# A two-block transformer kernel on one core: the first block's attention units in pairs

## The chip, the cores and the metric

The kernel runs on one core of a Trainium2 chip. The metric is device time in microseconds (us), smaller is better. A profiled execution comes with a trace of every instruction; its own time and the median of the runs without a profile are both given below.

## The reference, cut to what matters

Two transformer blocks run one after the other on 512 tokens of width 1024. The change is in the attention of the first block, which projects the normed tokens and mixes three branches:

- A, dilated attention: 4 heads in three groups of dilation 1, 4 and 16. The group of dilation 1 is banded over blocks of 128 tokens (each block looks at itself and the one before). The kernel computes the two dilated groups together, by residues ("D").
- B, sliding-window attention with 8 query heads over 2 key heads and a sink logit per head, in blocks of 128 as well.
- C, stick-breaking attention, 4 heads.

```python
def banded_attention(q, k, v, bias, mask):          # per head, block of 128 queries
    ...
    logits = jnp.einsum('nkgbqd,nkbsd->nkgbqs', qb, kw, ...) * SCALE
    logits = jnp.where(mask, logits + bias[:, :, None], -jnp.inf)
    m = jnp.max(logits, axis=-1)
    p = jnp.exp(logits - m[..., None])
    l = jnp.sum(p, axis=-1)
    num = jnp.einsum('nkgbqs,nkbsd->nkgbqd', p, vw.astype(jnp.float32))
...
    merged = g[:, :, 0] * (o_a @ w_br_a) + g[:, :, 1] * (o_b @ w_br_b) + g[:, :, 2] * (o_c @ w_br_c)
    return merged @ w_out
```

The FFN of the first block and the whole second block follow; nothing of them is changed.

## The kernel before, in words

**Jobs.** The projection of the first block is a list of 62 jobs (`jobs1`), one per slot p. A job is one 128-column weight tile against all 512 tokens: 8 contraction tiles, each as three matmuls (high by high, high by low, low by high parts of the operands), so 24 matmuls of 128x512. Jobs 0 to 29 make query, key and value tiles, 30 to 41 gates, 42 to 45 are branch products, then gates and branches alternate. On TensorE (PE) a slot is written out by hand: the first half of the job (`job_half(p, 0)`, 12 matmuls), work of the attention, the second half, more work of the attention.

**Weights of a job.** SP loads the tile into `w_raw`, two buffers, as soon as DVE has split the job two before. ScalarE (ACT) makes the high part (`split_hi`, L825), VectorE (DVE) the low part (`split_lo`, L1554), both for job p+2 in their slot p. After a job DVE copies its result out of PSUM (`evict1`, L1676); a gate goes through ACT's `gate_tanh` (L990).

**Attention units.** There are 16 units (`units1`): 4 blocks of A (0 to 3), 4 residues of D (4 to 7), and 8 of B (8 to 15: two groups of heads, 4 blocks each; units 8 to 15 are those from `NAD` on). A unit is four heads of one block. The first block of A and of each group of B sees one key block ("narrow", units 0, 8, 12), all others two ("wide"). A unit n goes through these steps:

1. PE `products` (L2843, L2847) in mid-slot: query by key, contraction of 64 rows, into PSUM banks 3s and 3s+1, s = n % 2.
2. DVE `logits` (L1695 scale and bias, L1701 row maxima), ACT `exps` (L901, four heads).
3. One slot later PE `turn` (L2866, 4 or 8 transposes of 128x128) in mid-slot, into banks of the same s; ACT `turned` (L910) copies them to `probT`.
4. PE `values` (L2878) at the end of that slot, into bank 3s. For A and D ACT copies the result out (`row_out`, L919); for B DVE scales it (`row_factors` L1717, `b_out` L1723).
5. For B, one slot later, PE `b_turn` (L2902, two output transposes) at the end of the slot, into bank 2 or 5 of the other s, and ACT `b_back` (L940) in its following slot, which counts `tb1_read` up.

Before the change each slot holds one unit's products: slots 8 to 11 for A, 25 to 28 for D, 31 to 38 for B. So a slot in the middle of such a run has the transposes of unit n-1 straight ahead of the products of unit n, and the values of n-1 at its end.

**Around it.** C's four heads have slots of their own between 12 and 25 (`c_products`, `c_sums`, `c_values`). Value tiles are transposed at the end of the slots in `slot_vt`. A and D are joined by `permute` (slot 30), `joint_max`, `joint_near`, `joint_far` on DVE (slots 31 to 33) and `a_turn` (L2896, slots of `slot_ta`) with ACT's `a_back` (L933). From slot 37 on ACT makes the high parts of the branch outputs (`o_upper`, L984, `slot_o`).

**Order.** Every engine works through its own list in program order, and each list is a loop over p. What sets the order is the sequence of the calls in that loop: on ACT it is v_copy, b_back, a_back, perm_back, turned, exps, joint_scales, c_upper, split_hi, c_weights, c_exps, gate_tanh, row_out, c_out, o_upper. Engines wait for each other by semaphores; PE's `set_free` makes products wait until the banks that they overwrite have been read:

```python
            def set_free(p, rows, c):
                wait(pe, vt_read, sum(q < p for q in slot_vt))
                wait(pe, tb1_read, sum(q < p for q in slot_tb1))
                ...
                wait(pe, oa_read, min(rows, NAD))
                wait(pe, ob_read, rows - NAD)
```

Of the kernel before, what the change touches and what calls it, by code (L numbers as in the profile page):

```python
# [116 lines left out]
def program(nc, x_d, meta_d, stream_d, params_d, const1_d, const2_d, bias_lhs_d, bias_rhs_d, scratch, out_d):  # L117
    ctx = ExitStack()
    with ctx:
# [180 lines left out]
        tb1_done, tb1_read = sem("tb1_done"), sem("tb1_read")  # L300
# [39 lines left out]
        def wait(eng, s, value):  # L340

            if not (isinstance(value, int) and value <= 0):
                eng.wait_ge(s, value)
# [33 lines left out]
        def following(half, s):  # L377
# [13 lines left out]
                 + [job for m in range(4, KT) for job in [("gate", m, n) for n in range(3)] + [("branch", m)]])  # L391
        N_JOBS1 = len(jobs1)
        ring1 = [p for p, job in enumerate(jobs1) if job[0] != "branch"]
        slot_p1 = {p: n for n, p in enumerate(list(range(8, 12)) + list(range(25, 29)) + list(range(31, 39)))}
        slot_t1 = {p + 1: n for p, n in slot_p1.items()}
        slot_tb1 = {p + 2: n for p, n in slot_p1.items() if n >= NAD}
        slot_c = {12 + 3 * c: c for c in range(C_HEADS)}
        slot_cum = {p + 2: c for p, c in slot_c.items()}
        slot_rest = {p + 3: c for p, c in slot_c.items()}
        slot_cv = {p + 4: c for p, c in slot_c.items()}  # L400
        SLOT_PERM, SLOT_JOINT = 30, 32
        slot_ta = {35: (0, 4), 36: (1, 1)}
        slot_vt = {4: (AV, 0), 5: (AV + 1, 1), 7: (CV, 2), 10: (CV + 1, 5), 13: (AV + 2, 5), 16: (AV + 3, 2),
                   19: (AV + 4, 5), 22: (AV + 5, 2), 25: (BV, 5)}
        turned_tiles = [t for t, _ in slot_vt.values()]
        slot_o = {37: [0], 38: [1], 39: [2], 40: [3, 7], 41: [6, 4, 5]}
# [413 lines left out]
        def _(act):  # L820
# [75 lines left out]
            def exps(n):  # L896
                s, w = n % 2, width1(n)
                act.wait_ge(l_done, n + 1)
                for pos, k, _, _ in heads1():
                    row = logit[:, s, pos * w:(pos + 1) * w]  # L900
                    last = nc.scalar.activation(row, row, ACT.Exp, bias=neg_max1(n)[:, k:k + 1], accum_out=row_sum1(n, k))  # L901
                last.then_inc(p_done, 1)

            def turned(n):

                s = n % 2
                for j, blocks in enumerate(t_batches(n)):
                    act.wait_ge(t_done, batch_at[n] + j + 1)
                    first, k = blocks[0][1], len(blocks)
                    last = nc.scalar.activation(probT[:, s, first:first + k, :],  # L910
                                                ps[:, t_bank(s, j), 0:k * P].rearrange("p (a n) -> p a n", n=P), ACT.Copy)
                last.then_inc(t_read, 1)

            def row_out(n):

                kind, _, b = units1[n]
                act.wait_ge(o_done, n + 1)
                dst = oa_n[:, b, :, :] if kind == "A" else od_r[:, b, :, 0:HD]
                nc.scalar.activation(dst, ps[:, 3 * (n % 2), 0:4 * HD].rearrange("p (h d) -> p h d", d=HD), ACT.Copy  # L919
                                     ).then_inc(oa_read, 1)  # L920
# [15 lines left out]
            def b_back(n):  # L936

                _, u, b = units1[n]
                act.wait_ge(tb1_done, n - NAD + 1)
                nc.scalar.activation(xT[:, 2 + 2 * u:4 + 2 * u, P * b:P * (b + 1)][:, :, ::-1],  # L940
                                     ps[:, tb1_bank(n), 0:2 * P].rearrange("p (c n) -> p c n", n=P), ACT.Copy).then_inc(tb1_read, 1)
# [57 lines left out]
            for p in range(2, N_JOBS1):  # L999
                if p - 1 in slot_vt:  # L1000
                    v_copy(p - 1)
                if p - 1 in slot_tb1:
                    b_back(slot_tb1[p - 1])
                if p - 1 in slot_ta:
                    a_back(p - 1)
                if p - 1 == SLOT_PERM:
                    perm_back()
                if p in slot_t1:
                    turned(slot_t1[p])
                if p in slot_p1:  # L1010
                    exps(slot_p1[p])
                if p == SLOT_JOINT:
                    joint_scales()
                if p in slot_cum:
                    c_upper(slot_cum[p])
                split_hi(*following(p // 2, p % 2))
                if p in slot_rest:
                    c_weights(slot_rest[p])
                if p in slot_c:
                    c_exps(slot_c[p])  # L1020
                if jobs1[p][0] == "gate":
                    gate_tanh(p)
                if slot_t1.get(p, N1) < NAD:
                    row_out(slot_t1[p])
                if p in slot_cv:
                    c_out(slot_cv[p])
                for t in slot_o.get(p, []):
                    o_upper(t)
                if jobs1[p][0] == "branch":
                    merged_upper(jobs1[p][1])  # L1030
# [517 lines left out]
        def _(dve):  # L1548
# [165 lines left out]
            def row_factors(n):  # L1714
                s = n % 2
                dve.wait_ge(p_done, n + 1)
                V.reciprocal(stat[:, 24 + 4 * s:28 + 4 * s], stat[:, 16 + 4 * s:20 + 4 * s])  # L1717

            def b_out(n):
                s = n % 2  # L1720
                dve.drain()
                dve.wait_ge(o_done, n + 1)
                V.tensor_tensor(ob[:, s, :].rearrange("p (k d) -> p k d", d=HD), ps[:, 3 * s, 0:4 * HD].rearrange("p (k d) -> p k d", d=HD),  # L1723
                                stat[:, 24 + 4 * s:28 + 4 * s].unsqueeze(2).broadcast_to([P, 4, HD]), ALU.mult
                                ).then_inc(ob_read, 1)
# [79 lines left out]
            for p in range(2, N_JOBS1):  # L1805
                if p in slot_rest:
                    c_rest(slot_rest[p])
                if p in slot_cum:
                    c_soft(slot_cum[p])
                if p in slot_p1:  # L1810
                    logits(slot_p1[p])
                if p in slot_c:
                    c_logits(slot_c[p])
                if jobs1[p][0] != "branch":
                    evict1(p)
                else:
                    merge(p)
                if slot_p1.get(p, 0) >= NAD:
                    row_factors(slot_p1[p])
                split_lo(*following(p // 2, p % 2))  # L1820
                if slot_t1.get(p, 0) >= NAD:
                    b_out(slot_t1[p])
                if p == SLOT_JOINT - 1:
                    joint_max()
                if p == SLOT_JOINT:
                    joint_near()
                if p == SLOT_JOINT + 1:
                    joint_far()
                for t in slot_o.get(p, []):
                    o_lower(t)  # L1830
                if jobs1[p][0] == "branch":
                    merged_lower(jobs1[p][1])
# [811 lines left out]
        def _(pe):  # L2644
# [178 lines left out]
            def set_free(p, rows, c):  # L2823

                wait(pe, vt_read, sum(q < p for q in slot_vt))
                wait(pe, tb1_read, sum(q < p for q in slot_tb1))
                wait(pe, ta_read, sum(q < p for q in slot_ta))
                wait(pe, perm_read, int(p > SLOT_PERM))
                wait(pe, oa_read, min(rows, NAD))
                wait(pe, ob_read, rows - NAD)  # L2830
                wait(pe, oc_read, c)
# [26 lines left out]
                                    qkv[lo:lo + HD, CQ + c // 2, kb * P:SEQ], start=True, stop=True)  # L2858
                last.then_inc(cs_done, 1)

            def turn(n):
                s = n % 2
                pe.wait_ge(p_done, n + 1)
                for j, blocks in enumerate(t_batches(n)):
                    for i, (place, _) in enumerate(blocks):
                        last = T.transpose(ps[:, t_bank(s, j), i * P:(i + 1) * P], logit[:, s, place:place + P], ident)  # L2866
                    last.then_inc(t_done, 1)
# [69 lines left out]
            for p in range(2, N_JOBS1):  # L2937
                if jobs1[p][0] == "branch":
                    branch(p)
                    continue  # L2940
                job_half(p, 0)
                if p in slot_t1:
                    turn(slot_t1[p])
                if p in slot_cv:
                    c_values(slot_cv[p])
                if p == SLOT_PERM:
                    permute()
                if p in slot_p1:
                    products(p, slot_p1[p])
                if p in slot_c:  # L2950
                    c_products(p, slot_c[p])
                job_half(p, 1)
                if p in slot_t1:
                    values(slot_t1[p])
                if p in slot_cum:
                    c_sums(slot_cum[p])
                if p in slot_vt:
                    v_turn(p)
                if p in slot_tb1:
                    b_turn(slot_tb1[p])  # L2960
                if p in slot_ta:
                    a_turn(p)

# [682 lines left out]
```

## Time and profile before

| | before |
|---|---|
| median of 3 runs | 3037.25 us (3037.10 to 3037.55) |
| profiled execution, its time | 3036.75 us |
| profiled execution, its span | 3035.0 us |
| PE busy | 3020.6 us (100%), 20574 matmuls |
| DVE busy | 2121.6 us (70%) |
| ACT busy | 1451.5 us (48%) |
| chain that ended last | PE 80%, issue 16%, DVE 2%, ACT 1%, POOL 1% |

The span runs from the first to the last instruction; the execution's own time is 1.75 us longer. A busy share is the time in which an engine has an instruction under way. The ends of matmuls are modelled, so for PE the distance from one start to the next says more than a duration. The slots of this change (8 to 40) lie between 55 and 340 us of the span.

### The profile page before, as it was taken

To read this page: it belongs to the slowest core of one execution; us is meant where nothing else is said; L and a number is where in the kernel's file an instruction comes from. 1 tells how busy PE (TensorE), PEld (TensorE's weight loads), DVE (VectorE), ACT (ScalarE), POOL (GpSimd) and SP (SyncE) were. 2 spreads that over 40 slices of the span, in tenths; PEclk is the share of its full clock that TensorE was granted. 3 is DMA by queue.
4 is the path that set the end of the run, shared out by engine and by line. 5 is a ranking of instruction groups with operands and counts; after the bars stand their busy time and mean duration, and the time that the engine had idled before them with its cause. 6 is when DMAs were issued, how large, how long until landed. Compare 5 with 4: busy or idle time off the path is not lost.

```text
span 3035.0 us, 55718 instructions
## 1 busy us (share of the span) xinstructions
PE 3020.6 (100%) x20574; PEld 2762.9 (91%) x20574; DVE 2121.6 (70%) x3137; ACT 1451.5 (48%) x2555; POOL 190.2 (6%) x237
## 2 busy tenths in 40 slices
PE   9999999999999999999999999999999999999998
PEld 7778887888888799999999999999999999989998
DVE  5545645773576488877667788868887776778876
ACT  4454424442343365634752555535564465255542
POOL 1000000000000011100000011001110000001100
PEclk9999999999999999999999999999999999999999
DMA  4111322222222267543121477336753322247734
GB/s 162 63 63 63 104 98 99 94 93 97 97 90 97 83 173 176 145 119 98 67 66 57 139 181 181 107 112 170 176 156 112 105 67 67 71 143 190 176 105 125
DMA packets 131033, 347.94 MB, mean 115 GB/s; under 512 B 14798, under 2 KB 16334, under 8 KB 130752
## 3 DMA queue, kind: packets, MB, share of 16 engines
q1 hardware_dynamic: 103536, 292.34, 28.6%
q0 software_dynamic: 27056, 53.16, 10.4%
q8 instruction: 107, 1.75, 0.2%
q14 instruction: 46, 0.38, 0.0%
q10 hardware_dynamic: 288, 0.31, 0.0%
HBM read 343.58 MB, written 2.17 MB: 114 GB/s over the span
## 4 chain that ended last, share of the span: by engine, by line
PE 80%; issue 16%; DVE 2%; ACT 1%; POOL 1%; DVEq 0%; POOLq 0%; DMA 0%; ACTq 0%
PE ps L2659 26%; PE ps L2793 10%; PE ps L3069 9%; PE ps L3066 9%; PE ps L3067 8%; PE ps L3135 6%; PE ps L3424 3%; PE ps L2810 1%; PE ps L3117 1%; PE ps L3118 1%; PE ps L3119 1%; PE ps L2878 1%; PE ps L3202 1%; PE ps L2737 1%; PE ps L2866 0%
## 5 line engine op out<-in xcount | busy, mean ns | idle before, releaser
L825 ACT ACTIVATE w_hi<-w_raw 128x1024 fp32r<-128x1024 f32 (+1 forms) x325 | 340.6, 1048 | 580.0 <-PE ps L2659 261.5
L1554 DVE TENSOR_TENSOR w_lo<-w_raw,w_hi 128x1024 fp32r<-128x1024 f32 (+1 forms) x333 | 403.0, 1210 | 204.6 <-ACT w_hi L825 198.7
L2659 PE MATMUL ps<-h_hi,w_hi 128*128 128x512 f32 (+1 forms) x832 | 275.0, 359 | 0.6 <-DVE w_lo L1554 0.4
L2659 PE MATMUL ps<-h_lo,w_hi 128*128 128x512 f32 (+1 forms) x832 | 274.2, 358 | 0.0
L2659 PE MATMUL ps<-h_hi,w_lo 128*128 128x512 f32 (+1 forms) x832 | 272.9, 356 | 0.0
L3202 PE MATMUL ps<-h_hi,w_hi 128*128 128x264 f32 (+1 forms) x864 | 254.2, 294 | 0.4 <-DVE mix L2371 0.3
L3202 PE MATMUL ps<-h_hi,w_lo 128*128 128x264 f32 (+1 forms) x864 | 245.4, 284 | 0.0
L3202 PE MATMUL ps<-h_lo,w_hi 128*128 128x264 f32 (+1 forms) x864 | 245.1, 284 | 0.0
L1195 ACT ACTIVATE h_spare<-ps 128x264 f32<-128x264 f32 (+1 forms) x304 | 118.3, 389 | 133.8 <-PE ps L3069 133.5
L3069 PE MATMUL ps<-t_hi,w_lo 128*128 128x264 f32 (+1 forms) x608 | 173.5, 285 | 0.0
L3069 PE MATMUL ps<-h_hi,w_lo 128*128 128x264 f32 (+1 forms) x608 | 173.3, 285 | 0.0
L3067 PE MATMUL ps<-t_lo,w_hi 128*128 128x264 f32 (+1 forms) x608 | 172.9, 284 | 0.0
L3202 PEld LDWEIGHTS ps<-h_hi,w_hi 128*128 128x128 f32 x864 | 162.9, 188 | 10.9 <-issue 7.9
L3066 PE MATMUL ps<-h_hi,w_hi 128*128 128x264 f32 (+1 forms) x608 | 172.8, 284 | 0.0
L3066 PE MATMUL ps<-t_hi,w_hi 128*128 128x264 f32 (+1 forms) x608 | 172.5, 284 | 0.0
L3066 PE MATMUL ps<-t_hi,wx_hi 128*128 128x264 f32 (+1 forms) x608 | 172.1, 283 | 0.3 <-DVE wx_lo L2033 0.3
L3069 PE MATMUL ps<-t_hi,wx_lo 128*128 128x264 f32 (+1 forms) x608 | 172.4, 284 | 0.0
L2659 PEld LDWEIGHTS ps<-h_hi,w_hi 128*128 128x128 f32 x832 | 147.5, 188 | 27.3 <-DVE w_lo L1554 1.4
L3067 PE MATMUL ps<-h_lo,w_hi 128*128 128x264 f32 (+1 forms) x608 | 172.2, 283 | 0.0
L3067 PE MATMUL ps<-t_lo,wx_hi 128*128 128x264 f32 (+1 forms) x608 | 171.8, 283 | 0.0
L2659 PE MATMUL ps<-f_lo,w_hi 128*128 128x512 f32 (+1 forms) x564 | 171.7, 342 | 0.0
L2659 PE MATMUL ps<-f_hi,w_hi 128*128 128x512 f32 (+1 forms) x564 | 171.3, 342 | 0.0
(490 smaller groups left out, 8712.2 us busy)
## 6 DMA issues: line engine op xcount, KB each, us to landing
w_raw<-in_stream SPq DMA_DIRECT2D x384, 512.0 KB, 3.3
s_raw<-in_stream SPq DMA_DIRECT2D x152, 256.0 KB, 4.4
s_raw<-in_stream POOLq DMA_DIRECT2D x152, 256.0 KB, 4.0
tmp<-in_stream SPq DMA_DIRECT2D x76, 256.0 KB, 5.0
w_raw<-in_stream SPq DMA_DIRECT2D x32, 256.0 KB, 2.6
w_mix<-in_stream SPq DMA_DIRECT2D x24, 256.0 KB, 3.6
w_mix<-in_stream SPq DMA_DIRECT2D x12, 512.0 KB, 4.9
w_mix<-in_stream POOLq DMA_DIRECT2D x24, 256.0 KB, 4.8
```

The costliest lines, as they stand in the source:

```text
L825: nc.scalar.activation(w_hi[:, s, 0:n], w_raw[:, s, 0:n], ACT.Copy).then_inc(hi_done, 1)
L1195: nc.scalar.activation(copies[:, slot, :], ps[:, bank_no, 0:hn], ACT.Copy, scale=scale).then_inc(copied, 1)
L1554: V.tensor_tensor(w_lo[:, s, 0:n], w_raw[:, s, 0:n], w_hi[:, s, 0:n].bitcast(F32), ALU.subtract).then_inc(lo_done, 1)
L2659: last = T.matmul(out[:, p, :], w[:, s, j * P:(j + 1) * P], x[:, k, c0:c1], start=start and j == 0 and r == 0, stop=stop and j == len(ks) ...
L2737: last = T.matmul(outs[u][:, p, :], w[:, u, k * P:(k + 1) * P], x[:, k, c0:c1], start=k == 0 and t == 0, stop=k == KT - 1 and t == 2)
L2793: last = T.matmul(out, w[:, s, k * P:(k + 1) * P], x[:, k, 0:SEQ], start=k == 0 and r == 0, stop=k == KT - 1 and r == 2)
L3066: T.matmul(ps[:, out, 0:hn], w_up[:, c], x_up[:, k0 + j, cols], start=start and j == 0, stop=False, skip_group_check=shared)
L3067: T.matmul(ps[:, out, 0:hn], w_up[:, c], x_low[:, k0 + j, cols], start=False, stop=False, skip_group_check=shared)
L3069: last = T.matmul(ps[:, out, 0:hn], w_low[:, c], x_up[:, k0 + j, cols], start=False, stop=stop and j == KH - 1, skip_group_check=shared)
L3135: last = T.matmul(ps[:, number[name], 0:hn], w[:, d % 2, c], x[:, k, cols], start=name not in begun, stop=ends and r == 2 and D_CLOSE[p][n ...
L3202: last = T.matmul(out, w[:, s, k * P:(k + 1) * P], x[:, k, cols], start=k == 0 and r == 0, stop=k == KT - 1 and r == 2)
L3424: last = T.matmul(bank((6, 0)[s], n_out)[:, p, :], w[:, s, k * P:(k + 1) * P], x[:, k % 4, c0:c1], start=first and k == ks[0] and r == 0, ...
```

## The change

Units go in pairs: products of units 2i and 2i+1 stand in one slot, their transposes and values in the next one, and for B the output transposes of both in the one after. The slots are 8, 10 (A), 26, 28 (D), 31, 33, 35, 37 (B); no slot has products and transposes any more. On DVE the logits of both units come one after the other, `row_factors` moves behind `split_lo`; on ACT both exps, both `turned`, both `b_back` stand together. `turn` waits for the output transposes' copies of all earlier slots (`tb1_read`). One value tile is transposed in slot 11 instead of 10, one of the joint output's transposes in slot 34 instead of 35.

```diff
-        slot_p1 = {p: n for n, p in enumerate(list(range(8, 12)) + list(range(25, 29)) + list(range(31, 39)))}
-        slot_t1 = {p + 1: n for p, n in slot_p1.items()}
-        slot_tb1 = {p + 2: n for p, n in slot_p1.items() if n >= NAD}
+        slot_p1 = {p: (2 * i, 2 * i + 1) for i, p in enumerate((8, 10, 26, 28, 31, 33, 35, 37))}
+        slot_t1 = {p + 1: pair for p, pair in slot_p1.items()}
+        slot_tb1 = {p + 2: pair for p, pair in slot_p1.items() if pair[0] >= NAD}
...
-        slot_ta = {35: (0, 4), 36: (1, 1)}
-        slot_vt = {4: (AV, 0), 5: (AV + 1, 1), 7: (CV, 2), 10: (CV + 1, 5), 13: (AV + 2, 5), 16: (AV + 3, 2),
+        slot_ta = {34: (0, 4), 36: (1, 1)}
+        slot_vt = {4: (AV, 0), 5: (AV + 1, 1), 7: (CV, 2), 11: (CV + 1, 5), 13: (AV + 2, 5), 16: (AV + 3, 2),
...
# ACT, in the loop over p
-                if p - 1 in slot_tb1:
-                    b_back(slot_tb1[p - 1])
+                for n in slot_tb1.get(p - 1, ()):
+                    b_back(n)
...
-                if p in slot_t1:
-                    turned(slot_t1[p])
-                if p in slot_p1:
-                    exps(slot_p1[p])
+                for n in slot_t1.get(p, ()):
+                    turned(n)
+                for n in slot_p1.get(p, ()):
+                    exps(n)
...
# DVE, in the loop over p
-                if p in slot_p1:
-                    logits(slot_p1[p])
+                for n in slot_p1.get(p, ()):
+                    logits(n)
...
-                if slot_p1.get(p, 0) >= NAD:
-                    row_factors(slot_p1[p])
                 split_lo(*following(p // 2, p % 2))
-                if slot_t1.get(p, 0) >= NAD:
-                    b_out(slot_t1[p])
+                for n in slot_p1.get(p, ()):
+                    if n >= NAD:
+                        row_factors(n)
+                for n in slot_t1.get(p, ()):
+                    if n >= NAD:
+                        b_out(n)
...
# PE
             def set_free(p, rows, c):
...
-                wait(pe, tb1_read, sum(q < p for q in slot_tb1))
+                wait(pe, tb1_read, 2 * sum(q < p for q in slot_tb1))
...
-            def turn(n):
+            def turn(p, n):
                 s = n % 2
                 pe.wait_ge(p_done, n + 1)
+                wait(pe, tb1_read, 2 * sum(q < p for q in slot_tb1))
...
-                if p in slot_t1:
-                    turn(slot_t1[p])
+                for n in slot_t1.get(p, ()):
+                    turn(p, n)
...
-                if p in slot_p1:
-                    products(p, slot_p1[p])
+                for n in slot_p1.get(p, ()):
+                    products(p, n)
...
-                if p in slot_t1:
-                    values(slot_t1[p])
+                for n in slot_t1.get(p, ()):
+                    values(n)
...
-                if p in slot_tb1:
-                    b_turn(slot_tb1[p])
+                for n in slot_tb1.get(p, ()):
+                    b_turn(n)
```

## Rows read from the trace of the kernel before

**Rows 1.** The page: busy us of each engine, share of the span, instructions.

```profile
PE 3020.6 (100%) x20574; PEld 2762.9 (91%) x20574; DVE 2121.6 (70%) x3137; ACT 1451.5 (48%) x2555; POOL 190.2 (6%) x237
```

**Rows 2.** Waits of PE, whole span: us in total, times, longest.

```profile
PE ps L2766 <- DVE norm_work L1627: 1.6, 1, 1.6
...
PE ps L2847 <- DVE tmp L1723: 0.3, 1, 0.3
```

**Rows 3.** Windows: stretch, us, busy (instructions) by engine, granted clock, DMA.

```profile
core 0: us, PE busy (x) PEld busy (x) DVE busy (x) ACT busy (x) POOL busy (x), PEclk, DMA share, GB/s
...
55.00:340.00 285.00, 284.61 (x1546) 228.89 (x1546) 142.49 (x187) 138.86 (x273) 0.00 (x0) 1.00 0.19 63
```

**Rows 4.** Timeline of PE, slot 8: start, us, instruction, out<-in, count.

```profile
59.66 0.40 PE L2793 MATMUL ps<-h_hi,w_lo 128*128 128x512 f32 x1
59.98 0.72 PE L2847 MATMUL ps<-qkv 64*128 64x128 f32 x8
60.62 0.50 PE L2793 MATMUL ps<-h_hi,w_hi 128*128 128x512 f32 x1
60.96 0.40 PE L2793 MATMUL ps<-h_lo,w_hi 128*128 128x512 f32 x1
...
66.07 0.39 PE L2793 MATMUL ps<-h_hi,w_lo 128*128 128x512 f32 x1
```

**Rows 5.** Timeline of PE, slots 36 to 39.

```profile
299.78 0.50 PE L2793 MATMUL ps<-h_hi,w_hi 128*128 128x512 f32 x1
...
306.95 1.04 PE L2866 MATMUL ps<-params,logit 128*128 128x128 f32 x8
307.92 1.14 PE L2847 MATMUL ps<-qkv 64*128 64x256 f32 x8
308.98 0.50 PE L2793 MATMUL ps<-h_hi,w_hi 128*128 128x512 f32 x1
...
313.60 0.39 PE L2902 MATMUL ps<-params,tmp 128*128 128x128 f32 x2
313.74 0.48 PE L2793 MATMUL ps<-h_hi,w_hi 128*128 128x512 f32 x1
...
326.33 1.04 PE L2866 MATMUL ps<-params,logit 128*128 128x128 f32 x8
327.12 0.49 PE L2793 MATMUL ps<-h_hi,w_hi 128*128 128x512 f32 x1
```

**Rows 6.** Timeline of DVE, slots 33, 35 and 36; [idle before <- releaser].

```profile
271.99 1.22 DVE L1695 SCALAR_TENSOR_TENSOR logit<-ps,bias_b 128x1024 f32<-128x1024 f32 x1
...
274.50 0.68 DVE L1676 TENSOR_TENSOR qkv<-ps,rstd 128x512 f32<-128x512 f32 x1
...
290.21 0.69 DVE L1695 SCALAR_TENSOR_TENSOR logit<-ps,bias_b 128x512 f32<-128x512 f32 x1 [1.00 <-PE ps L2847]
...
299.89 1.23 DVE L1695 SCALAR_TENSOR_TENSOR logit<-ps,bias_b 128x1024 f32<-128x1024 f32 x1 [3.74 <-PE ps L2847]
```

**Rows 7.** Timeline of ACT, slots 35 to 38.

```profile
291.78 0.40 ACT L901 ACTIVATE logit<-logit,stat 128x129 f32<-128x129 f32 x1 [1.67 <-DVE stat L1701]
...
302.53 0.51 ACT L901 ACTIVATE logit<-logit,stat 128x257 f32<-128x257 f32 x1 [3.11 <-DVE stat L1701]
...
304.52 1.04 ACT L825 ACTIVATE w_hi<-w_raw 128x1024 fp32r<-128x1024 f32 x1
305.46 0.71 ACT L990 ACTIVATE qkv<-qkv,gate_half 128x512 f32<-128x512 f32 x1
306.08 0.36 ACT L940 ACTIVATE xT<-ps 128x256 f32<-128x256 f32 x1
306.34 0.58 ACT L933 ACTIVATE xT<-ps 128x512 f32<-128x512 f32 x1
...
315.28 0.62 ACT L984 ACTIVATE o_hi<-xT 128x512 fp32r<-128x512 f32 x1
315.80 0.36 ACT L940 ACTIVATE xT<-ps 128x256 f32<-128x256 f32 x1
```

More of the change, by code:

```diff
@@ L1022, in _ @@
                     gate_tanh(p)
-                if slot_t1.get(p, N1) < NAD:
-                    row_out(slot_t1[p])
+                for n in slot_t1.get(p, ()):
+                    if n < NAD:
+                        row_out(n)
                 if p in slot_cv:
@@ L2952, in _ @@
                 job_half(p, 1)
-                if p in slot_t1:
-                    values(slot_t1[p])
+                for n in slot_t1.get(p, ()):
+                    values(n)
                 if p in slot_cum:
```

## The prediction

> **What bounds the kernel now.** I read the busy lines of the page first: the reader is to see PE busy for 100% of the span, with ACT at 48% and DVE at 70% [rows 1]. Then the list of waits of PE over the whole span: the longest single wait is 1.6 us, in the first 20 us, and of those in the attention that the change touches there is one, 0.3 us, products behind DVE's b_out [rows 2]. Then the stretch of that attention alone: from 55 to 340 us PE has 284.61 of 285.00 us busy, with the clock at 1.00 [rows 3]. So the end is set by PE's own stream, and time moves in two ways only: instructions or seams that leave this stream, and waits that enter it. A PE end is modelled, so I measure PE by the distance between starts, in the timeline.
>
> **Units of cost on PE.** Between the job matmul at 60.96 and the one at 66.07 lie 22 steps: 0.232 us each [rows 4], so a half job of 12 takes 2.78. The first matmul of a job after products takes 0.34 (60.62 to 60.96), 0.11 more: the price of coming back. Job to products: 59.66 to 59.98 is 0.32, 0.09 more than a step: the price of going in from a job [rows 4]. Eight transposes take 0.79 when a job follows (326.33 to 327.12) and 0.97 when products follow (306.95 to 307.92): products straight after transposes cost 0.18. Products of a wide unit take 1.06 (307.92 to 308.98), the output transposes of one unit 0.14 (313.60 to 313.74) [rows 5].
>
> **The change part by part: what leaves PE's stream.** Before, 13 of the 16 units' products, and the first stick-breaking products in slot 12, stand straight behind transposes: 14 x 0.18 = 2.52 us. After, no slot holds both; 7 more entries go in from a job: 7 x 0.09 = 0.63. Net 1.9 us. Returns to a job: in mid-slot 19 become 18 (slots 12 and 25 keep theirs, for stick-breaking work); at slot ends 18 (values in 16 slots, output transposes alone in slot 40, a turned value tile in 25) become 13 (values in 8, output transposes in 4, slot 25); 6 x 0.11 = 0.7. The wait of products for b_out [rows 2] goes, 0.3: in the new order both b_outs come right behind the values, with a half job ahead of the next products. Instructions themselves are the same in number. Sum: 2.9 us less; between 1.2 (if going in from a job costs 0.18 too, and only half of the returns counts) and 3.3.
>
> **What enters: a wait for the output transposes' copies.** turn() now waits until every earlier b_back is done. b_turn of a pair stands at the end of its third slot (33, 35, 37), and in the next slot (34, 36, 38) the next pair's transposes wait for ACT's two b_backs. On ACT these are queued behind everything of slot p: both exps, split_hi, gate_tanh. I take t0 as the end of the first unit's products in slot p (the start of what follows on PE) and follow both engines.
>
> ACT, first as it is now, in slot 36: products end and the job goes on at 299.78 [rows 5], which is t0; DVE starts the logits at 299.89, t0 + 0.11 [rows 6], the exps start at 302.53 (2.64 later), split_hi 1.99 later at 304.52, gate_tanh 0.94 later at 305.46, b_back 0.62 later at 306.08 [rows 7], and with 0.36 for the copy it is done at t0 + 6.66. PE's transposes start at 306.95 [rows 5], t0 + 7.17: half a microsecond to spare, so no wait stands there now. With pairs, DVE does the second unit's logits before it is free: 271.99 to 274.50, 2.51 us for one wide unit back to back with what follows [rows 6]. ACT's whole queue moves by those 2.51, since the second exps wait for the second logits, and a second b_back adds 0.26 (306.08 to 306.34 for a copy of the same size). Copies done at 0.11 + 2.51 + 2.64 + 1.99 + 0.94 + 0.62 + 0.26 + 0.36 = t0 + 9.43; with 0.06 for the signal PE goes on at 9.5.
>
> PE in the new order: second products 1.06, return and half job 2.78 + 0.11, two output transposes 0.28, return and half job 2.89: it comes to the transposes at t0 + 7.12, for the values have moved out of this slot. Wait in slot 34: 2.4 us. In slot 36 the first unit of the pair is narrow (one key block): its logits hold DVE about 1.46 instead of 2.51 (a narrow unit's exps start 1.57 behind its logits, 290.21 to 291.78 [rows 6, 7]; for a wide one it is 2.64 against the 2.51 until DVE goes on, so 0.11 to 0.13 of it is signal), so the copies come 1.05 sooner: 1.3 us. In slot 38 an o_upper stands on ACT ahead of b_back, 0.52 (315.28 to 315.80 [rows 7]): 2.9 us. Sum 6.6 us. Slots 9, 11, 27, 29 and 32 have no output transposes ahead of them and wait for exps alone. Each of the sums is a chain of measured steps; allowing 0.3 us each way on every one gives 5.7 to 7.5.
>
> Queued behind that wait on PE are both transposes, the second half job and both values; DVE's eviction of that job and ACT's probT copies come later by as much, and none of them is late for anything but PE itself.
>
> **Edits that I cost at nothing, with their cover.** The second unit's transposes wait for its exps, which end at t0 + 0.11 + 2.51 + 2.64 + 2.0 = 7.3; PE gets to them at about t0 + 7.5 (products 1.06, whole job 5.67, first transposes 0.79). That is 0.2 to 0.5 us of cover in slots 11, 27 and 29, more where the first unit is narrow; were it gone, four such slots would cost what ACT is late, some 0.5 us each. split_hi and split_lo of job p+2 move back by 2.51 us in a pair's slot and end near t0 + 9.5; the job starts near t0 + 17, and the load of the job after, which SP issues behind split_lo, has a further slot. Moving row_factors behind split_lo takes DVE's wait for exps off the split; b_out waits for values anyway. The joint scaling in slot 32 ends some 3 us behind the values, the next logits start 4 us behind them. The turned value tile that moves from slot 10 to 11 is copied long before slot 22 reads it; the joint output's transpose that moves from 35 to 34 has joint_far done some 5 us ahead even without PE's wait.
>
> **Sum.** 6.6 - 2.9 = 3.7 us longer. The profiled execution, 3036.75 us, would become 3040.5; the median of the runs shown is 0.5 above it, so 3041.0 us. Bounds of the two terms: from 5.7 - 3.3 = 2.4 to 7.5 - 1.2 = 6.3, that is 3039.6 to 3043.5 for this case. About 0.2% (6 us) is what a measurement of this kernel can tell from no change.
>
> **Rivals.** First, the wait costs no more than now: ACT gets to b_back before PE gets to the transposes. For it speaks that today the copy is just in time [rows 5, 7]; against it, that the pair puts 2.5 us more on DVE ahead of ACT and only 1.06 more on PE. It would give -2.9: 3034.4 us. The change then does what it says and nothing more; that is also the case without any new wait.
>
> Second, and slower: the clock falls. The attention runs at 1.00 throughout [rows 3], with no wait above 0.3 us; the longest wait anywhere is 1.6 us [rows 2], so no row excludes a fall from 2.4 to 1.2 GHz behind waits of 2.4 and 2.9. Place: the half job and values behind the transposes of slots 34 and 38. Price: a half job at half the clock takes up to 2.78 more; the transposes and values around it could add as much again. One half job after two waits: 3.7 + 5.6 = 9.3, 3046.5 us; with as much again, 3052. It decides from waits longer than the 1.6 us seen. The Trainium skill ("TensorE: Matmul & The Clock Gate", Why this matters for your kernels) warns that an idle gap between bursts of matmuls drops the clock to half; the trace of before has no such fall to hold it against.
>
> Third, exps come late in every pair: if DVE or ACT start 0.8 us later than I have it, slots 11, 27, 29 and 32 wait up to 0.5 us each and the three waits grow by 0.8: 3.7 + 2.0 + 2.4 = 8.1, 3045.3 us. Against it: DVE stands idle before the logits in most of these slots, as in the one that starts at 299.89, 0.11 behind the products [rows 6].
>
> **How the numbers follow.** Forecast 0.72, first rival 0.08, clock 0.11, late exps 0.09. The forecast lies within 0.2% but for its upper edge (0.06 of its 0.72), the first rival is within it but for an edge (0.02 of its 0.08), the clock and the late exps are beyond it for 0.14 of their 0.20. Faster 0.02, same 0.78, slower 0.20. The range runs from 3037.5, between the forecast's lower bound and the first rival, to 3046.5, which takes in the late exps and the lower price of the clock.
>
> **What would show it.** In the list of waits of PE: transposes waiting for ACT's xT copy, three times, 2.4, 1.3 and 2.9 us, at about 277, 298 and 319 us. Transposes that a job always follows, at 0.79; products 0.32 behind the last job matmul, eight times; no wait of products for b_out. Split and eviction of jobs later on ACT and DVE without PE waiting for them. Wrong: no wait of transposes at all, one in slots 11, 27 or 29, a granted clock below 1.00 after 270 us, or a job that waits for its weights.

## The result, and the profile after

| | before | after |
|---|---|---|
| median, 13 runs each | 3037.25 us (3036.56 to 3039.52) | 3044.34 us (3043.48 to 3045.03) |
| profiled execution, time and span | 3036.75, 3035.0 us | 3043.48, 3041.7 us |
| PE busy | 3020.6 us, 20574 matmuls | 3020.2 us, 20574 matmuls |

The ratio is 1.0023, 95% interval [1.0016, 1.003]: slower by 7.1 us. The time lies in the stated range (3037.5 to 3046.5) and on the forecast's side, but 3.3 us above the forecast and 0.8 above the upper end of the forecast's own bounds (3043.5), and with 0.23% just beyond the 0.2% within which I had put 0.78 of the chance.

PE does the same work, and the span is longer by what PE waits and by what it does slowly. The list of waits of PE after (us in total, times, longest) has two entries that answer to none of [rows 2]; the wait of products for b_out is gone:

```profile
PE ps L2870 <- ACT xT L940: 6.7, 3, 2.9
PE ps L2769 <- DVE norm_work L1628: 1.6, 1, 1.6
...
PE ps L2913 <- ACT soft_r L965: 0.7, 1, 0.7
```

L2870 are the transposes, L940 is b_back: the three predicted waits. L2913 is c_sums of the first stick-breaking head, which the prediction does not have. The timeline of PE after, slots 33 and 34, answers to [rows 5]:

```profile
270.81 2.00 PE L2850 MATMUL ps<-qkv 64*128 64x256 f32 x16
...
275.65 0.60 PE L2906 MATMUL ps<-params,tmp 128*128 128x128 f32 x4
276.00 0.48 PE L2796 MATMUL ps<-h_hi,w_hi 128*128 128x512 f32 x1
...
278.65 0.40 PE L2796 MATMUL ps<-h_hi,w_lo 128*128 128x512 f32 x1
281.46 3.07 PE L2870 MATMUL ps<-params,logit 128*128 128x128 f32 x16 [2.41 <-ACT xT L940]
284.18 0.78 PE L2796 MATMUL ps<-h_hi,w_hi 128*128 128x512 f32 x1
284.75 0.63 PE L2796 MATMUL ps<-h_lo,w_hi 128*128 128x512 f32 x1
285.18 0.55 PE L2796 MATMUL ps<-h_hi,w_lo 128*128 128x512 f32 x1
285.57 0.39 PE L2796 MATMUL ps<-h_hi,w_hi 128*128 128x512 f32 x1
285.80 0.39 PE L2796 MATMUL ps<-h_lo,w_hi 128*128 128x512 f32 x1
```

The half job ends 0.23 behind 278.65, at 278.88; the transposes start at 281.46. From start to start the wait costs 2.58, more than the 2.41 shown, because the modelled end of the last matmul lies later than the point where the next could start. Then the reader is to see the second loss: 16 transposes take 2.72 (281.46 to 284.18), and the first two job matmuls behind them 0.57 and 0.43. In slot 11 of the same run, where nothing waits, the transposes take 1.67 and the first two job matmuls 0.31 and 0.23:

```profile
84.79 1.92 PE L2870 MATMUL ps<-params,logit 128*128 128x128 f32 x16
86.46 0.47 PE L2796 MATMUL ps<-h_hi,w_hi 128*128 128x512 f32 x1
86.77 0.40 PE L2796 MATMUL ps<-h_lo,w_hi 128*128 128x512 f32 x1
87.00 0.40 PE L2796 MATMUL ps<-h_hi,w_lo 128*128 128x512 f32 x1
```

The windows after (as [rows 3]) show why:

```profile
278.00:281.50 3.50, 1.09 (x6) 0.58 (x5) 1.30 (x4) 3.31 (x10) 0.00 (x0) 1.00 0.00 0
281.50:284.20 2.70, 2.70 (x17) 2.70 (x17) 2.42 (x4) 1.68 (x3) 0.00 (x0) 0.61 0.60 194
284.20:287.70 3.50, 3.50 (x15) 2.85 (x14) 0.00 (x0) 0.71 (x2) 0.00 (x0) 0.81 0.00 0
287.70:300.00 12.30, 12.30 (x84) 10.44 (x83) 7.26 (x11) 4.59 (x14) 0.00 (x0) 1.00 0.12 44
...
283.00:285.00 2.00, 2.00 (x10) 1.90 (x9) 0.99 (x1) 1.49 (x3) 0.00 (x0) 0.50 0.52 211
```

The granted clock has a mean of 0.61 and 0.81 in the two stretches behind the wait. From 283 to 285 us it is 0.50, the lower level, 1.2 GHz; it is back at 1.00 afterwards. The queue that made PE wait, ACT after in slots 33 and 34, answers to [rows 7]:

```profile
274.64 0.51 ACT L901 ACTIVATE logit<-logit,stat 128x257 f32<-128x257 f32 x1 [7.45 <-DVE stat L1702]
...
277.14 0.51 ACT L901 ACTIVATE logit<-logit,stat 128x257 f32<-128x257 f32 x1 [0.42 <-DVE stat L1702]
...
279.13 1.04 ACT L825 ACTIVATE w_hi<-w_raw 128x1024 fp32r<-128x1024 f32 x1
280.08 0.71 ACT L990 ACTIVATE qkv<-qkv,gate_half 128x512 f32<-128x512 f32 x1
280.69 0.63 ACT L940 ACTIVATE xT<-ps 128x256 f32<-128x256 f32 x2
```

The second exps start 2.50 behind the first, as long as DVE needs for one wide unit; split_hi and gate_tanh follow, and only then the copies for which PE stands. Now the account, from the starts in both timelines, in us:

| stretch | before | after | difference |
|---|---|---|---|
| start to slot 8's products | 59.98 | 60.32 | +0.34 |
| slots 8 to 13, A | 47.37 | 46.65 | -0.72 |
| slots 13 to 14, to the job behind c_sums | 8.72 | 9.75 | +1.03 |
| slots 14 to 25 | 83.40 | 83.40 | 0 |
| slots 25 to 30, D | 46.77 | 46.02 | -0.75 |
| slots 30 to 41, B | 97.09 | 104.04 | +6.95 |
| the rest of the span | 2691.67 | 2691.52 | -0.15 |

Together +6.7, the difference of the spans. Nothing is changed ahead of slot 8. In the ten profiles with pairs, this one and those of the experiments below, slot 8's products start between 60.24 and 60.81 us, so the 0.34 there is taken for a difference between executions; with one profile of the kernel before, that is not shown. In B the waits are 2.58 + 1.52 + 3.09 = 7.2 and the slow stretch 1.05 (transposes) + 0.58 (half job 3.47 instead of 2.89) = 1.6, so 1.9 was saved.

### The profile page after: what moved, and what is told of

It reads as the page before. It is cut to its first block, busy times and chain, and to the rows that moved or that the text cites. A ratio compares the mean times of both kernels' runs of the same rounds, so it can differ in the third digit from the quotient of the medians.

```text
span 3041.7 us, 55723 instructions
## 1 busy us (share of the span) xinstructions
PE 3020.2 (99%) x20574; PEld 2762.0 (91%) x20574; DVE 2118.7 (70%) x3137; ACT 1452.4 (48%) x2555; POOL 190.3 (6%) x237
## 4 chain that ended last, share of the span: by engine, by line
PE 79%; issue 16%; DVE 2%; ACT 1%; POOL 1%; DVEq 1%; POOLq 0%; DMA 0%; ACTq 0%
PE ps L2662 26%; PE ps L2796 9%; PE ps L3073 9%; PE ps L3070 8%; PE ps L3071 8%; PE ps L3139 6%; PE ps L3428 3%; PE ps L2813 1%; PE ps L3121 1%; PE ps L3122 1%; PE ps L3123 1%; PE ps L2882 1%; PE ps L3206 1%; PE ps L2740 1%; PE ps L2870 0%
```

## The experiments

All were timed beside the kernel before, whose medians were 3037.33 (e1 to e4), 3037.27 (e5 to e7) and 3037.25 us (e8, e9). Times are medians of 11 runs (7 in e3).

**e1, the change again.**

> The changed kernel itself, as the base of this series and for a second profile. Theory W (the waits of the transposes for b_back, some 7.2 us from start to start, and one new wait of c_sums in slot 14, 1.0 us): the same four waits at the same places with the same lengths within 0.1 us, time 3044.3 us. Theory C (the granted clock falls behind some of these waits and that adds 1.6 us per fall): the stretch behind slot 34, 36 or 38 shows a clock below 1.00, not necessarily at the same slot as in the first profile. If the fall of the clock is chance of one run and has nothing to do with the waits, it is seen at some other place or nowhere.

3043.77 us, ratio 1.0022 [1.0013, 1.0031]. Waits and fall of the clock are where they were, as its list of waits and its windows say:

```profile
PE ps L2870 <- ACT xT L940: 6.7, 3, 2.9
...
PE ps L2913 <- ACT soft_r L965: 0.7, 1, 0.7
```

```profile
277.00:288.00 11.00, 8.59 (x42) 7.22 (x40) 4.57 (x8) 6.71 (x17) 0.00 (x0) 0.84 0.15 48
```

So the fall is not the chance of one execution alone. That it comes behind the wait of 2.4 us and not behind that of 2.9 was open here.

**e2, the copies between the two exps.**

```diff
-                for n in slot_tb1.get(p - 1, ()):
-                    b_back(n)
+                if p not in slot_t1:
+                    for n in slot_tb1.get(p - 1, ()):
+                        b_back(n)
...
-                for n in slot_p1.get(p, ()):
-                    exps(n)
+                for i, n in enumerate(slot_p1.get(p, ())):
+                    exps(n)
+                    for m in slot_tb1.get(p, ()) if i == 0 else ():
+                        b_back(m)
```

> Pairs as in the change, but ACT copies the two output transposes between the exps of the pair's first and second unit, not behind both exps, split_hi and gate_tanh. Theory W: the copies end at t0 + 5.4 us, before PE comes to the transposes at t0 + 7.0; the three waits go (7.2), with them the fall of the clock (1.6 in the profile of the change): 3044.3 - 8.8 = 3035.5 us, 3035.2 to 3036.5. Rival E (the second exps are late anyway, so a wait for exps takes the place): transposes of the second unit wait 0.5 us or more in slots 34, 36 and 38, time 3037 to 3040. Rival P (pairs cost PE time by themselves): 3040 or more.

3035.07 us, 8.7 less than e1, ratio to before 0.9991 [0.9982, 1.0]. ACT and PE of this run in slots 33 and 34, timelines:

```profile
275.13 0.51 ACT L901 ACTIVATE logit<-logit,stat 128x257 f32<-128x257 f32 x1 [7.45 <-DVE stat L1705]
...
277.12 0.63 ACT L940 ACTIVATE xT<-ps 128x256 f32<-128x256 f32 x2
277.64 0.50 ACT L901 ACTIVATE logit<-logit,stat 128x257 f32<-128x257 f32 x1
...
279.62 1.04 ACT L825 ACTIVATE w_hi<-w_raw 128x1024 fp32r<-128x1024 f32 x1
```

```profile
279.14 0.39 PE L2799 MATMUL ps<-h_hi,w_lo 128*128 128x512 f32 x1
279.37 1.91 PE L2873 MATMUL ps<-params,logit 128*128 128x128 f32 x16
281.04 0.48 PE L2799 MATMUL ps<-h_hi,w_hi 128*128 128x512 f32 x1
```

The same window as in e1:

```profile
277.00:288.00 11.00, 11.00 (x76) 9.92 (x75) 7.52 (x11) 7.87 (x20) 0.00 (x0) 1.00 0.20 57
```

The copies start at 277.12, in the gap that ACT had anyway between the two exps; the transposes start 0.23 behind the last job matmul and take 1.67. The second exps end at about 279.6 and the second unit's transposes do not wait for them: rivals E and P fall. The list of waits has no transposes any more (of slots 8 to 41 only c_sums is in it), and the clock stays at 1.00. The one cause, ACT's order, carries both the waits and the fall of the clock.

**e3 and e5, useless matmuls in the waits.** e3 has 5, 3 and 6 of them, e5 2, 1 and 3:

```diff
                 pe.wait_ge(p_done, n + 1)
+                for _ in range({34: 2, 36: 1, 38: 3}.get(p, 0) if s == 0 else 0):
+                    T.matmul(ps[:, 0, :], ones, params[:, 0:512], start=True, stop=True)
                 wait(pe, tb1_read, 2 * sum(q < p for q in slot_tb1))
```

> The change with matmuls of no use (5, 3 and 6 of 128x512, into a bank that is free there) on PE ahead of the wait for b_back in slots 34, 36 and 38: 0.46 us each, 2.3, 1.4 and 2.8 us, less than the waits of 2.6, 1.5 and 3.1. Theory C: the time is filled with work, the clock stays at 1.00 and transposes and half job behind it run at full speed: 1.6 us per fall less, 3042.7 us, at most 3043.2. Without theory C: 3044.3 us, or up to 0.3 more where the last useless matmul ends behind the copy.

> As the run with useless matmuls, but fewer, because one of them took 0.86 us there and not the 0.46 that was counted: 2, 1 and 3 of them, 1.7, 0.9 and 2.6 us, less than the waits of 2.6, 1.5 and 3.1. Theory C: the clock stays at 1.00 behind slot 34 and the time is that of the change less the one fall seen there, 3043.8 - 1.6 = 3042.2 us (up to 3042.6). Without theory C (the fall is no consequence of the wait): a clock below 1.00 in the same stretch, and 3043.8 us.

e3 took 3046.72 us, a miss of sizing: one such call took 0.86, not 0.46 (it stands in the trace as two matmuls, 0.43 from start to start), so the filling (4.3, 2.6, 5.2) was longer than the waits. e5 took 3041.81 us, 2.0 less than e1. Its list of waits, and the same window as in e1:

```profile
PE ps L2872 <- ACT xT L940: 1.3, 3, 0.6
```

```profile
277.00:288.00 11.00, 10.39 (x59) 8.13 (x58) 5.79 (x9) 7.82 (x18) 0.00 (x0) 1.00 0.16 49
```

PE still comes to the transposes too early and does nothing useful meanwhile, but with the wait filled the clock stays at 1.00, and the time of the fall is saved.

**e8, the first wait alone filled**, that of slot 34 (`{34: 2}`).

> The change with two useless matmuls (1.7 us) ahead of the wait in slot 34 alone; the waits of slots 36 and 38, 1.4 and 2.9 us, stay empty. If a wait of some 2.4 us or more is enough for the clock to fall, and slot 38 was spared only because slot 34 came before it, the clock now falls behind slot 38 and the time stays near 3043.8 us. If the length of the wait alone does not decide, the clock stays at 1.00 and the time is 3043.8 - 1.6 = 3042.2 us.

3043.68 us, as e1 (3043.77): the first of the two cases. Windows, and the timeline of PE in slot 38:

```profile
277.00:288.00 11.00, 10.38 (x61) 8.14 (x59) 5.79 (x9) 7.91 (x18) 0.00 (x0) 1.00 0.14 49
...
320.00:325.00 5.00, 2.07 (x11) 1.75 (x10) 1.96 (x4) 3.73 (x9) 0.00 (x0) 0.84 0.25 84
325.00:329.00 4.00, 4.00 (x19) 3.59 (x18) 0.00 (x0) 1.79 (x3) 0.00 (x0) 0.77 0.07 27
```

```profile
323.28 3.55 PE L2872 MATMUL ps<-params,logit 128*128 128x128 f32 x16 [2.93 <-ACT xT L940]
326.49 0.63 PE L2796 MATMUL ps<-h_hi,w_hi 128*128 128x512 f32 x1
326.95 0.40 PE L2796 MATMUL ps<-h_lo,w_hi 128*128 128x512 f32 x1
```

With slot 34 mended the clock falls behind slot 38, where the transposes now take 3.21 (1.70 in e1 at that place). In the profiled executions the fall is paid at one of the two, and by the medians filling the first gains nothing. Why in the change the later, longer wait was spared stays open. It may not be so in every execution. The executions without a profile have only a mean clock for the whole run: it is 0.998 in the six longest of the 13 runs after and in the three longest each of e1 and e8, and 0.999 or 1.00 in all others whose clock is on record. A longer stretch at the lower level or a second fall would do that, and e8's shortest run, 3042.01, is as short as one without a fall would be. No trace shows either.

**e4, pairs for A and D alone.**

```diff
-        slot_p1 = {p: (2 * i, 2 * i + 1) for i, p in enumerate((8, 10, 26, 28, 31, 33, 35, 37))}
+        slot_p1 = {**{p: (2 * i, 2 * i + 1) for i, p in enumerate((8, 10, 26, 28))}, **{31 + i: (8 + i,) for i in range(8)}}
```

(with `slot_ta`, the counts of `tb1_read` and the waits of `turn` as before the change)

> Pairs for A and D alone; B's eight units one per slot as before the change. Theory W: no wait for b_back; A and D give 0.7 each, c_sums in slot 14 waits 1.0: 3037.25 - 1.5 + 1.0 = 3036.8 us, within 0.3. Rival E (exps late in a pair): transposes wait in slots 11, 27, 29, and the time is 3038 or more. Rival P: 3038 or more without a wait shown.

3037.17 us, ratio 0.9999 [0.999, 1.0008]; the wait of c_sums, 0.7, is in its list, no wait of transposes is. The time is 0.4 above the 3036.8 expected, with runs between 3036.46 and 3037.90: A and D give about what c_sums takes.

**e6, c_sums of the first head one slot later.**

```diff
-        slot_cum = {p + 2: c for p, c in slot_c.items()}
-        slot_rest = {p + 3: c for p, c in slot_c.items()}
-        slot_cv = {p + 4: c for p, c in slot_c.items()}
+        slot_cum = {p + 2 + (c == 0): c for p, c in slot_c.items()}
+        slot_rest = {p + 3 + (c == 0): c for p, c in slot_c.items()}
+        slot_cv = {p + 4 + (c == 0): c for p, c in slot_c.items()}
...
-        slot_vt = {4: (AV, 0), 5: (AV + 1, 1), 7: (CV, 2), 11: (CV + 1, 5), 13: (AV + 2, 5), 16: (AV + 3, 2),
+        slot_vt = {4: (AV, 0), 5: (AV + 1, 1), 7: (CV, 2), 11: (CV + 1, 5), 13: (AV + 2, 5), 17: (AV + 3, 2),
```

> The change, with the first stick-breaking head's c_sums in slot 15 instead of 14 (its c_rest and c_values one slot later too, and the value tile of slot 16 turned in slot 17). Theory S (the pair took transposes and values out of slot 12 and so the cover of ACT's chain for that head): the wait of c_sums, 1.0 us from start to start, goes: 3043.8 - 1.0 = 3042.8 us, if nothing else comes to wait in slots 15 to 18. Otherwise the wait is found again at c_values of slot 17 or c_products of slot 18, and the time stays at 3043.8. As all of B comes 1 us earlier, the place where the clock falls may be another one.

3042.34 us, 1.4 less than e1; the profiled executions differ by 1.05 (3043.39 to 3042.34). No wait of c_sums, c_values or c_products is in its list; the three waits for b_back are unchanged, and the clock falls behind slot 34 again (0.84 in 277 to 288). The wait in the change, PE and then ACT in slots 12 to 14:

```profile
96.18 2.42 PE L2860 MATMUL ps<-qkv 64*128 64x512 f32 x8
...
112.74 0.40 PE L2796 MATMUL ps<-h_hi,w_lo 128*128 128x512 f32 x1
113.88 0.50 PE L2913 MATMUL ps<-soft_r,sum_lhs 128*128 128x512 f32 x1 [0.74 <-ACT soft_r L965]
```

```profile
102.64 1.26 ACT L952 ACTIVATE probT<-logit 128x1280 f32<-128x1280 f32 x1
...
112.36 1.47 ACT L965 ACTIVATE soft_r<-probT 128x640 fp32r<-128x640 f32 x2 [1.55 <-DVE probT L1767]
```

The same stretch in the kernel before, PE and then ACT; L2878 are the values of unit 3, which the change takes out of this slot:

```profile
94.77 2.42 PE L2857 MATMUL ps<-qkv 64*128 64x512 f32 x8
...
100.01 1.89 PE L2878 MATMUL ps<-qkv,probT 128*128 128x64 f32 x16
...
113.35 0.39 PE L2909 MATMUL ps<-soft_r,sum_lhs 128*128 128x512 f32 x1
```

```profile
111.22 1.48 ACT L965 ACTIVATE soft_r<-probT 128x640 fp32r<-128x640 f32 x2 [1.54 <-DVE probT L1766]
```

**e7, both mends.**

> Both together: copies between the exps, c_sums of the first head one slot later. Theories W and S: no wait of PE in slots 8 to 41; 3035.1 - 1.0 = 3034.1 us, against 3037.3 of the kernel before: what pairing takes out of PE's stream, 3.3 us. If S is wrong: 3035.1.

3033.66 us, ratio to before 0.9987 [0.9978, 0.9996]: 3.6 us faster than before and, with e9, the fastest of all. No wait of PE in slots 8 to 41.

**e9, e7 with row_factors ahead of split_lo again.**

> Both mends (copies between the exps, c_sums one slot later), with row_factors ahead of split_lo again, as before the change. The prediction costs that move at nothing: split_lo waits for split_hi, which ACT does behind the same exps. Expected 3033.7 us, within 0.5. If the move of row_factors was needed, jobs wait for w_lo in slots 33, 35, 37 or 39 and the time rises by that.

3033.74 us. In the mended kernel the move is worth nothing either way, as costed.

## Why the prediction was right or wrong, step by step

- **What bounds the kernel**: right. What moved the time in every run was a wait of PE, its clock, or a seam in its stream.
- **What leaves PE's stream, 2.9 us**: the mechanism was right, the size a little low. 0.7 + 0.75 + 1.9 = 3.3 by the account, at the upper bound; e7 against before gives 3.6. The lower bound, 1.2, does not follow from its words: seven entries at 0.18 and half of the returns leave 2.52 - 1.26 + 0.33 + 0.3 = 1.9.
- **The wait for the copies, 6.6 us**: right in cause, in place and in there being three. Predicted 2.4, 1.3, 2.9 at 277, 298, 319 us; PE came to them at 278.9, 302.1, 321.8. Shown as waits they are 2.41, 1.35, 2.92, from start to start 2.58, 1.52, 3.09, in all 7.2: the term was 0.6 short, since in slots 33 and 34, with t0 at 271.89 (0.11 ahead of the logits at 272.00), the release came at t0 + 9.57 instead of 9.5 and PE at t0 + 6.99 instead of 7.12. e2 shows the cause.
- **Edits costed at nothing**: this is the step that failed. It follows what the moved instructions wait for, not what the work that was moved away had covered. Slot 12's end lost the values of unit 3, 1.70 us (100.01 to 101.71 before), which stood between the first stick-breaking products and c_sums. Before, PE came to c_sums 113.35 - 94.77 = 18.6 us behind c_products, and ACT's chain for that head ended 17.9 behind them (at 112.70). Now PE is ready after 112.97 - 96.18 = 16.8 us, and ACT's chain ends at 113.83, 17.65 behind c_products. Nobody's work got slower; a cover went. The wait is 0.91 from start to start, and 1.03 with the first step behind it; e6 takes it out (1.05 in the profiled executions, 1.4 by the medians), and so does e7 against e2 (1.4 by the medians). The rest of that part held: exps of the second unit hide (e2), row_factors costs nothing (e9), no job waits for its weights.
- **The clock**, a rival with 0.11: it came, once instead of twice, at 1.6 us and not the 2.8 per half job of its lower price, because the fall lasted through the transposes and only the first matmuls of the half job. A granted clock below 1.00 after 270 us was among the prediction's own signs of being wrong. By the Trainium skill ("TensorE: Matmul & The Clock Gate", Why this matters for your kernels) idle gaps between bursts of matmuls drop the clock. The traces agree in that it fell behind waits of 2.41, 2.42 and 2.93 us (after, e1, e8) and stayed at 1.00 with the waits filled (e5). They differ in that these gaps are shorter than the one of which the Trainium skill warns there, and in that a wait of 2.92 us in the change was spared. The forecast should have carried it as a term and not as a rival.
- **Late exps**, 0.09, and **no wait**, 0.08: neither came.

The sum as it was: 7.2 + 1.0 + 1.6 - 3.3 = 6.5 against a forecast of 3.7. With c_sums and without the fall it would have been 4.9, within 0.2% (e5, with the waits filled, is 4.5 above the kernel before); the clock carried it over. That the time still lies in the stated range is luck more than merit of the forecast's terms: c_sums and the clock stood at nothing in its sum, and the range reached so far up only because it took in the clock and the late exps as rivals.

## What to carry to other kernels

When two units are put together, follow the queue of every engine that is in program order for what now stands behind two units' work instead of one, and look for the gap in that queue where the waited-for piece fits: here ACT had to wait for DVE between the two exps anyway, and moving two small copies there turned 0.2% slower into even, and 0.1% faster with the second mend. And ask of each slot that loses work what that work was covering. A wait on the busy engine is to be counted from start to start, and with the clock behind it.

## What the runs showed of the hardware that was not expected

A wait of 2.41 us on PE was followed by a mean granted clock of 0.61 and 0.81 over the next 6 us, which cost 1.6 us on top of the wait, while one of 1.35 us had no such effect in any profile. A second wait of 2.93 us some 43 us later passed at 1.00 in e1, and fell to 0.84 and 0.77 in e8, where the first was filled; the length alone does not tell which wait is hit. A matmul call of 128x512 with `ones` and `params` as operands took 0.86 us at the full clock and stands in the trace as two matmuls (28 for 14 calls in e3), where a job's matmul takes 0.23.
